# Context key and value units of the state output, moved from around the z stage to the second norm

**Trace summary.** The page is one execution under the profiler, slowest core; times in us unless marked ns, Lnnn a source line. Parts: engine busy times, 40 slices in busy tenths (PEclk is TensorE's granted clock), DMA queues, the critical chain, the costliest instruction groups (busy, mean ns, idle before and its releaser), DMA issues.

```text
span 636.4 us, 10529 instructions; the slowest of 8 cores (630.8 to 636.4 us)
## 1 busy us (share of the span) xinstructions
PE 588.5 (92%) x4382; PEld 570.8 (90%) x4382; DVE 438.8 (69%) x769; ACT 192.9 (30%) x290; POOL 89.0 (14%) x53
## 2 busy tenths in 40 slices
PE   0766999999999999999999999989999899999996
PEld 0755999999999999988899999978898899999996
DVE  4899878686763576989999535747663255577774
ACT  5745471212130433000020147201021421165552
POOL 1069003121212440000004232000000000000000
PEclk9976999999999999999999999989999799999999
DMA  8996803435434899850047999899998299999931
GB/s 254 343 317 182 272 16 99 134 105 160 133 99 135 241 302 342 264 140 1 1 124 209 280 304 315 248 321 334 331 332 285 91 308 314 334 336 312 321 136 38
DMA packets 37920, 140.22 MB, mean 220 GB/s; under 512 B 4208, under 2 KB 4336, under 8 KB 37616
## 3 DMA queue, kind: packets, MB, share of 16 engines
q1 hardware_dynamic: 37872, 139.54, 69.4%
HBM read 138.41 MB, written 1.11 MB: 219 GB/s over the span
## 4 chain that ended last, share of the span: by engine, by line
PE 80%; DMA 10%; DVE 5%; SPq 2%; ACT 2%; issue 1%; DVEq 0%; ACTq 0%
PE ps L1256 38%; PE ps L1240 14%; DMA ring<-w_shared 10%; PE ps L1498 7%; PE ps L1385 7%; PE ps L1500 3%; PE ps L1349 2%; PE ps L1410 2%; PE ps L1310 2%; PE ps L1218 1%; SPq L422 1%; DVE wlo_x L742 1%; PE ps L1192 1%; SPq L410 1%; DVE hhi L869 1%
## 5 line engine op out<-in xcount | busy, mean ns | idle before, releaser
L1256 PE MATMUL ps<-hown,ring 128*128 128x144 f32 (+1 forms) x896 | 118.3, 293 | 0.0
L1256 PEld LDWEIGHTS ps<-hown,ring 128*128 128x128 f32 x896 | 116.9, 190 | 0.0
L997 DVE SCALAR_TENSOR_TENSOR conv<-glu,vec,conv 128x192 f32<-128x192 f32 x240 | 81.7, 415 | 0.0
L1256 PEld LDWEIGHTS ps<-h,ring 128*128 128x128 f32 x512 | 66.1, 197 | 4.1 <-ACT h L701 2.2
L1256 PE MATMUL ps<-h,ring 128*128 128x144 f32 x512 | 67.7, 296 | 1.9 <-ACT h L701 1.8
L1498 PE MATMUL ps<-hidp,m2hi 128*128 128x288 f32 x256 | 63.3, 340 | 0.7 <-issue 0.7
L758 DVE SCALAR_TENSOR_TENSOR macc<-ring,cond,macc 128x1024 f32<-128x1024 f32 x42 | 51.9, 1279 | 14.6 <-DMA ring<-w_shared 14.6
L1500 PE MATMUL ps<-hidp,m2lo 128*128 128x144 f32 x248 | 57.0, 230 | 0.0
L742 DVE TENSOR_TENSOR m2lo<-ring,m2hi 128x1024 fp32r<-128x1024 f32 x32 | 38.1, 1222 | 15.3 <-ACT m2hi L536 15.1
L1498 PEld LDWEIGHTS ps<-hidp,m2hi 128*128 128x128 f32 x256 | 47.8, 189 | 0.9 <-issue 0.9
L1500 PEld LDWEIGHTS ps<-hidp,m2lo 128*128 128x128 f32 x248 | 47.5, 191 | 0.0
(11 more groups left out here) (233 smaller groups left out, 1065.4 us busy)
## 6 DMA issues: line engine op xcount, KB each, us to landing
ring<-w_shared SPq DMA_DIRECT2D x232, 512.0 KB, 7.6
xT<-x_t SPq DMA_DIRECT2D x8, 576.0 KB, 12.9
xraw<-x_rows SPq DMA_DIRECT2D x8, 512.0 KB, 8.9
ring<-w_mine SPq DMA_DIRECT2D x6, 512.0 KB, 4.8
dist<-dist_t SPq DMA_DIRECT2D x1, 2080.0 KB, 12.1
rope<-rope_t SPq DMA_DIRECT2D x1, 1024.0 KB, 14.3
xo<-x_own SPq DMA_DIRECT2D x1, 576.0 KB, 8.7
y_t<-outb SPq DMA_DIRECT2D x2, 288.0 KB, 2.1
```

Source lines behind the costliest of these rows:

```text
L997: dve.scalar_tensor_tensor(grid(conv[:, k, :]), src, w, grid(conv[:, k, :]), ALU.mult, ALU.add).then_inc(cv, 1)
L1256: mm = pe.matmul(out, slot(u)[:, k, :], rhs(k), start=(first and k == 0), stop=(last and k == KB - 1))
```

**Old kernel.**

| stretch, us from the span's start | TensorE busy | granted clock | DMA share | what runs |
|---|---|---|---|---|
| 219 to 277 | 58.00 of 58.00 | 1.00 | 0.90 | RG, U |
| 277 to 323 | 46.00 of 46.00 | 1.00 | 0.07 | z |
| 323 to 330.4 | 7.40 of 7.40 | 1.00 | 0.51 | SV |
| 330.4 to 377.3 | 46.90 of 46.90 | 1.00 | 0.88 | V |
| 425 to 472 | 43.64 of 47.00 | 1.00 | 0.99 | CO, RO |
| 472 to 489 | 16.59 of 17.00 | 1.00 | 0.96 | WO |
| 489 to 498 | 7.09 of 9.00 | 0.96 | 0.30 | norm sums, state, first M1 unit |
| 498 to 530 | 32.00 of 32.00 | 0.90 | 0.74 | M1 |
| 563 to 631 | 67.44 of 68.00 | 1.00 | 0.68 | M2 |

**Computes.**

```python
# one trunk layer: 1024 latent tokens and 128 context tokens, D 1024, 4 heads, DK 256, DV 512, fp32
h = rmsnorm(x) * (1 + sc1) + sh1
u, q, k, v, rg, bg = split(h @ w_in)
A = silu(rmsnorm(dwconv31(glu(u)))) @ w_conv_out
y, s_final = retention_scan(q, k * DK ** -0.5, v, log_gamma, s0)      # both directions, per head
B = (silu(rg) * head_norm(y)) @ w_ret_out
x = x + g1 * ((sigmoid(ga) * A + sigmoid(gb) * B) @ w_out)
h2 = rmsnorm(x) * (1 + sc2) + sh2
x = x + g2 * (relu(h2 @ w_mlp1) ** 2 @ w_mlp2)
# outputs: final rmsnorm(x) of both token groups, and for the context tokens
# s_final = sum_j k_dec[j] * k[j] (outer) v[j], one 256 x 512 matrix per direction and head
```

**Patch.** SK and SV leave their places in the list of units and follow WO. TensorE now does SK between the last WO unit and the norm's sums, SV after the sums (before M1), and `state` after the second pair of M1 units. VectorE scales kd after it has written the normed h2, ScalarE copies vst after the affine part of h2, and st_sb one pair of M1 units later. V now follows z with nothing between them.

```diff
@@ early_items
-    items += [...] + [("SC", H - 1), ("MC",), ("SK",)]
+    items += [...] + [("SC", H - 1), ("MC",)]
@@ stream_units
-    units += [("SV", e) for e in range(4)]
     for h in range(H):
         for x in (0, 1):
             units += [("S0", h, x), ("V", h, 2 * x), ("V", h, 2 * x + 1)]
...
-    units += [("WO", n) for n in range(KB)]
+    units += [("WO", n) for n in range(KB)] + [("SK", 0), ("SK", 1)] + [("SV", e) for e in range(4)]
@@ ScalarE: the copy of vst, from ahead of copy_y to behind h2
+                act.wait_ge(pe_units, USED["SV", 3])
+                act.activation(vst[:, :], ps[:, 7, :], ACT.Copy).then_inc(vst_ok, 1)
                 for i in range(16):
-                    if i == 2:
+                    if i == 3:
                         for x in (0, 1):
                             act.wait_ge(st_full, x + 1)
@@ VectorE: kd, from the second RG pair to behind h2
-                        dve.wait_ge(q_rot, 6 * H)
-                        dve.tensor_scalar(kd[:, :], ps[:, 6, 0:DK], kdec[:, 0:1], DK ** -0.5, ALU.mult, ALU.mult).then_inc(kd_ok, 1)
...
+                dve.wait_ge(pe_units, USED["SK", 1])
+                dve.wait_ge(dka, 2)
+                dve.tensor_scalar(kd[:, :], ps[:, 6, 0:DK], kdec[:, 0:1], DK ** -0.5, ALU.mult, ALU.mult).then_inc(kd_ok, 1)
@@ TensorE
-                    elif it[0] == "SK":
-                        context_units("SK", 2, 6)
...
-                pe.wait_ge(rs_ok, 2)
-                context_units("SV", 4, 7)
...
+                pe.wait_ge(mrow_ok, 5)
+                context_units("SK", 2, 6)
                 for k in range(KB):
                     pe.wait_ge(s2_ok, k + 1)
                     mm = pe.matmul(ps[:, 5, 0:OWN], ones_d[:, :], sq2[:, k, :], start=(k == 0), stop=(k == KB - 1))
                 mm.then_inc(n2_full, 1)
                 pe.wait_ge(mod_ok, 8)
-                state()
+                context_units("SV", 4, 7)
...
                 for i in range(16):
                     own_units("M1", i, h2_block if i == 0 else lambda k: h2[:, k, :])
+                    if i == 1:
+                        state()
```

More of the change, by code:

```diff
@@ L81, in early_items @@
         items += m() + [("K", h, 0), ("SC", h - 1), ("Q", h)] + m() + [("K", h, 1)]
-    items += [("RG", 0), ("RG", 1), ("MS",)] + [("RG", i) for i in range(2, NBANK)] + [("SC", H - 1), ("MC",), ("SK",)]
+    items += [("RG", 0), ("RG", 1), ("MS",)] + [("RG", i) for i in range(2, NBANK)] + [("SC", H - 1), ("MC",)]
     assert next(mb, None) is None
@@ L98, in stream_units @@
             units += [("Q", it[1], 0), ("Q", it[1], 1)]
-        elif it[0] == "SK":
-            units += [("SK", 0), ("SK", 1)]
         elif it[0] == "RG":
@@ L632, in _ @@
                                        scale=lgt[:, 7, H * d + h:H * d + h + 1]).then_inc(eq_ok, 1)
-                act.wait_ge(pe_units, USED["SV", 3])
-                act.activation(vst[:, :], ps[:, 7, :], ACT.Copy).then_inc(vst_ok, 1)
                 def copy_y(h):
@@ L963, in _ @@
                 for i in range(8):
-                    if i == 1:
-                        dve.wait_ge(pe_units, USED["SK", 1])
-                        dve.wait_ge(dka, 2)
-                        dve.wait_ge(q_rot, 6 * H)
-                        dve.tensor_scalar(kd[:, :], ps[:, 6, 0:DK], kdec[:, 0:1], DK ** -0.5, ALU.mult, ALU.mult).then_inc(kd_ok, 1)
                     dve.wait_ge(sr_ok, i + 1)
@@ L1208, in sum_rows @@
                         pe.wait_ge(mrow_ok, f + 2)
-                        pe.wait_ge(vst_ok, 1)
+                        pe.wait_ge(rs_ok, 2)
                     if f == MF - 1:
@@ L1370, in _ @@
                 pe.wait_ge(mod_ok, 5)
-                pe.wait_ge(kd_ok, 1)
                 pe.matmul(ps[:, 6, :], ones[:, :], psum_j[:, :], start=True, stop=True)
@@ L1387, in _ @@
                     mm.then_inc(z_full, 1)
-                pe.wait_ge(rs_ok, 2)
-                context_units("SV", 4, 7)
                 def state():
+                    pe.wait_ge(kd_ok, 1)
                     pe.wait_ge(vst_ok, 1)
```

**Effect.** Run time went up by 0.84%.

The changed kernel takes 1.0084 times as long as the kernel before (95% interval 1.0066 to 1.0102), which on 637.58 us (median of 10 runs) is 642.9 us: 5.3 us more. Its undisturbed runs took 642.32 to 644.31 us. In many executions of the changed kernel and of the experiments, and of the kernel before on the experiments' chips, part or all of the cores had a lower mean clock, in the experiments' traces because the granted clock was limited to 0.81 for some 200 us, so those times (a median of 663.81 us over all 11 runs of the changed kernel) are not used.

The account below looks back on a forecast made before the run. TensorE was taken to set the end nearly everywhere: 637.96 - 1.1 (RG) - 2.9 (V) + 1.5 (clock) + 3.2 (second norm) = 638.7 us. Predicted 638.5 us, range 634 to 643.

Parts of the forecast that it names:

- SK's old place: Fourth RG pair: TensorE free at about 215.3 us, bank released at 218.0 instead of starting at 219.1; about 1.1 us gained.
- SV's old place: Between z and V: V waits for z, then 0.6 us for qs, so it gains about 2.9 us, not 7.1.
- 1.5 us for the clock: Behind z: the new hole of 3.5 us may lower TensorE's clock; 1.5 us allowed as a loss.
- The norm: Second norm, 489.1 to 563.4 us: 74.3 us becomes 77.5 us with SK, SV and state there; 3.2 us added.
- the 3 us of lost clock: Second norm: the hole that preceded a clock of 0.50 is now filled, the clock counted as kept; worth about 3 us.
- The strongest way to slower: Six units' loads now precede M1; TensorE waits up to 9.6 us more before M2, 651 us; slower by over 2%: 0.03.

**Why the prediction was right on the verdict and short on the size.**

The forecast was 638.5 us, range 634 to 643, no change within 2%. Measured were 642.9 us, 0.1 us inside the range and with an interval that reaches beyond it, so that the range held is partly luck. The main cause of the measured 5.3 us is the move of SK, the two key units. At the norm their 3.6 us are added in full, since nothing waits there. At their old place they had covered a wait of TensorE for a PSUM bank; without them it waits 2.7 us, and behind that wait the clock drops to between 0.50 and 0.69 on five of eight cores. So instead of starting 0.8 us sooner against the last scores, z starts 1.2 us later on the mean of the cores and 3.2 us later on the slowest, where 1.8 us of it are a second wait for a bank. Together that is 4.8 us on the mean, of which the late z is the smaller part; the mean span of the cores rose by 4.4 us. With only the value units moved, z was back at 62.8 us on every core whose clock was full that far, and the spans of cores with a like mean clock were 0.3 to 3.0 us below those of the kernel before, a rough comparison, as the clock was limited to 0.81 for part of these runs.

- SK's old place. The prediction saw that the fourth RG pair must wait for the bank that VectorE releases, and took 1.1 us of gain. The wait is there (2.73 us), and cores that kept their clock show 62.0 us from the last scores to z instead of 62.8, a gain of 0.8 us. This is the step that failed: the prediction allowed for a lower clock behind the wait at z, 3.5 us long, and not behind this one, 2.7 us long. With matmuls of a constant tile in this wait the clock stayed at 1.00 on all eight cores of each of two kernels. The Trainium skill, page "TensorE: Matmul & The Clock Gate", section "Part 1: The HAM clock gate", says that the clock's default state is throttled and that activity releases it. These traces agree: 0.50 to 0.69 behind the open wait on five cores, and 1.00 again from 227 us on.
- The token rows, which the prediction did not consider. Their loads are issued in step with the units that TensorE has used, and two of those were SK, used before the next RG units are: the first row load behind them was issued at 223.99 us instead of 219.51 us on core 6. ScalarE's waits for rows rose on core 6 from 15.2 to 19.8 us, and TensorE waited a second time for a bank, 1.8 us there, 0.9 us on core 2 and 0.3 us on core 5. Issuing five rows sooner removed that wait, but not the first one and not its lower clock.
- SV's old place. The forecast was a gain of 2.9 us less 1.5 us for the clock, 1.4 us in all; V's end came 1.2 us sooner against z on the mean, 0.7 us on the slowest core. The size was right, the reason only in part. The wait for z is there (3.6 us), and so is the one for qs: 0.54 us on core 2, which kept its clock. But core 2 ended V no sooner than the cores that lost theirs, 97.6 us after z's start. Behind the second head TensorE needs a sum from GpSimd that is complete 74.0 us after z's start on all cores of both kernels; TensorE used to come for it at 75.5 us, so some 1.5 us is the most that V could gain. The lost clock cost only core 6 something (0.7 us; its first unit took 4.21 instead of 2.13 us). That 1.5 us allowed for the clock and this limit agree in size is luck.
- The norm. The forecast for the sums to M2 with SV, M1 and the four state matmuls was 73.9 us (77.5 less SK's 3.6), with the clock kept; seven cores took 73.4 to 74.4 us, and the clock is 1.00. Core 6 took 76.2 us, of which 1.6 us are a wait for a load. What was mis-sized is what stood there before: the 3 us of lost clock were read off the slowest core. The eight cores of the kernel before took 71.6 to 74.3 us, with no lower clock at all on core 4. So from V's end to M2 the change costs 4.7 us on the mean of the cores (SK's 3.6 us less 0.7 us that the stretch ahead of the norm became shorter, and 1.8 us behind the sums), where 3.2 us were taken.
- The loads. The strongest way to slower, six more units ahead of M1 that TensorE would wait for up to 9.6 us, did not come about: behind the sums TensorE waited 1.6 us for a load on the slowest core and for none on the other seven. DMA time that had been idle took them: on core 6 the DMA share from 495 to 498 us is 0.63 where it was 0.00, and from 498 to 502 us 0.64 where it was 0.29.

Shown by runs: that the open wait at RG lowers the clock (filled, or with SK in it, 1.00 on every core), that the late rows do not, and that z is late with SK moved and not with SV moved. Read from traces, not isolated in a run: the 3.6 us at the norm, and GpSimd's sum as V's limit. Open: the time at a full clock of the kernels with one of the two moves or with filled waits, and why three cores kept their clock through the same wait.

**What to carry to other kernels.**

Before work is moved away, look for the wait that it covers: count the saving only up to the time when the next bank, operand or load is there, and allow for a lower clock behind a wait of TensorE which this opens (2.7 us here). Look also for the next engine whose result the stage needs: here a sum of GpSimd capped V's gain at some 1.5 us, and a filler for the clock could not have raised it. Work that is moved should go where TensorE waits anyway; SV did (7.1 us of work into the some 6 us in which the first M1 unit, 2 us of work, went block by block behind h2, for 1.8 us more time), SK did not, and the two should have been judged one by one. Read what a stage costs off all cores: one core's lost clock is luck, and the slowest of eight has most of the bad luck.

**What the runs showed of the hardware that was not expected.**

- The same 2.7 us wait lowered the clock on some cores and not on others in one and the same execution: on 5, 5, 5 and 6 of 8 cores in four kernels, on none of 16 in two kernels that filled it, and on none of 16 in two traces of a kernel that left SK in it. A wait of 2.7 us with a clock of 0.50 and 0.64 in the two windows behind it moved z by 3.2 us against a core that kept 1.00 (core 0 and core 3 of the changed kernel, 65.2 and 62.0 us from the last scores to z).
- Where the granted clock was held at 0.81 for a longer stretch, as in most runs of the experiments, a wait of TensorE still took the clock down to 0.51 (core 5, 342 to 345 us), and it came back to 0.81, not to 1.00.
- GpSimd's first addition of `ym` (128x288) took 8.66 us on core 2 before and 9.3 to 11.1 us in the changed kernel, starting 62.3 to 64.8 us after z's start and always ending at the same 73.4 to 73.5 us; the next one took 0.80 us on core 2. In both kernels VectorE's run of 43 convolution instructions ends 0.6 to 0.7 us ahead of that end on core 2. Whether that run holds it back was not tested.
